# Forming the SwiGLU pairs on VectorE, out of the PSUM banks

## The edit

GpSimd formed `(tanh*x + x)*y` in SBUF with three products and sums, cast it to the high half and subtracted for the low half. Now VectorE forms `(tanh + 1)*gate` straight from the gate's bank and multiplies the result by the up bank. Each of the two operations frees its bank. ScalarE keeps the tanh, drops both copies and casts the high half; GpSimd keeps the subtraction for the low half.

```diff
 # ScalarE
-                    free, _ = evacuated(at)
-                    act.wait_ge(S("products"), tiles_in(at)[-1] + 1)
...
                     if half == 0:
+                        act.wait_ge(S("products"), tiles_in(at)[-1] + 1)
                         if g >= 2:
                             act.wait_ge(S("u_done"), g - 1)
-                        A(evA[:, g % 2, 0:cols], o, ACT.Tanh, scale=0.5 / (W_UP * H_UP))
-                        A(evX[:, g % 2, 0:cols], o, ACT.Copy, scale=0.5 / (W_UP * H_UP)).then_inc(free, 1)
+                        A(evA[:, g % 2, 0:cols], o, ACT.Tanh, scale=0.5 / (W_UP * H_UP)).then_inc(S("u_tanh"), 1)
                     else:
-                        A(evY[:, g % 2, 0:cols], o, ACT.Copy, scale=U_UP / (W_UP * H_UP)).then_inc(free, 1)
+                        act.wait_ge(*evacuated(at))
+                        A(U[:, fs[0]:fs[-1] + 1, 0, 0:NT], evY[:, g % 2, 0:cols].rearrange("p (f n) -> p f n", n=NT),
+                          ACT.Copy).then_inc(S("u_high"), 1)
 # VectorE
+                if kind == "U":
...
+                    x, y, z = (t[:, m % 2, 0:cols] for t in (evA, evX, evY))
+                    free, _ = evacuated(at)
+                    if half == 0:
+                        dve.wait_ge(S("u_tanh"), m + 1)
+                        v.scalar_tensor_tensor(y, x, 1.0, o, ALU.add, ALU.mult).then_inc(free, 1)
+                    else:
+                        dve.wait_ge(S("products"), tiles_in(at)[-1] + 1)
+                        dve.drain()
+                        v.scalar_tensor_tensor(z, y, 0.5 * U_UP / (W_UP * H_UP) ** 2, o, ALU.mult, ALU.mult
+                                               ).then_inc(free, 1)
 # GpSimd
-                    wait_evacuated(pool, "U", b, step[2] - 1)
-                    g.tensor_tensor(x, x, y, ALU.mult)
-                    pool.drain()
-                    g.tensor_tensor(x, x, y, ALU.add)
-                    pool.drain()
-                    wait_evacuated(pool, "U", b, step[2])
-                    g.tensor_tensor(x, x, z, ALU.mult)
-                    pool.drain()
-                    g.tensor_copy(hi, rows)
-                    pool.drain()
+                    rows = evY[:, m % 2, 0:cols].rearrange("p (f n) -> p f n", n=NT)
+                    pool.wait_ge(S("u_high"), m + 1)
                     g.tensor_tensor(lo, rows, hi, ALU.subtract).then_inc(S("u_done"), 1)
```

More of the change, by code:

```diff
@@ L1767, in _ @@
                     dve.drain().then_inc(S("a_picked"), 1)
+                if kind == "U":
+                    NT = f_cols(b)
+                    half, fs = u_uses(b)[step[2]]
+                    m = u_groups_before(b) + step[2] // 2
+                    cols = NT * len(fs)
+                    o = bank[USE[at] % 2][:, 0:cols]
+                    x, y, z = (t[:, m % 2, 0:cols] for t in (evA, evX, evY))
[8 more added lines that the diff above has]
+                                               ).then_inc(free, 1)
                 if kind == "IS0":
@@ L1956, in _ @@
                     cols = NT * len(fs)
-                    x, y, z = (t[:, m % 2, 0:cols] for t in (evA, evX, evY))
                     hi, lo = (U[:, fs[0]:fs[-1] + 1, s, 0:NT] for s in range(2))
-                    rows = x.rearrange("p (f n) -> p f n", n=NT)
-                    wait_evacuated(pool, "U", b, step[2] - 1)
-                    g.tensor_tensor(x, x, y, ALU.mult)
-                    pool.drain()
-                    g.tensor_tensor(x, x, y, ALU.add)
-                    pool.drain()
-                    wait_evacuated(pool, "U", b, step[2])
-                    g.tensor_tensor(x, x, z, ALU.mult)
-                    pool.drain()
-                    g.tensor_copy(hi, rows)
-                    pool.drain()
+                    rows = evY[:, m % 2, 0:cols].rearrange("p (f n) -> p f n", n=NT)
+                    pool.wait_ge(S("u_high"), m + 1)
                     g.tensor_tensor(lo, rows, hi, ALU.subtract).then_inc(S("u_done"), 1)
```

## The program it belongs to

```python
x = x + jnp.einsum('btc,cd->btd', mix, w_out_l)
h = rmsnorm(x, ffn_g)
u = jax.nn.silu(jnp.einsum('btd,df->btf', h, wg)) * jnp.einsum('btd,df->btf', h, wu)   # D_FF = 2816
return x + jnp.einsum('btf,fd->btd', u, wd)
```

## The kernel as it stood

| | |
|---|---|
| median of 3 runs | 4368.05 us (4365.05 to 4376.63) |
| the profiled execution's own time | 4378.81 us |
| its span | 4377.0 us |
| granted TensorE clock, mean | 0.866 |
| TensorE matmul, busy | 3323.5 us (76%) |
| VectorE, busy | 2340.7 us (53%) |
| ScalarE, busy | 1192.3 us (27%) |
| GpSimd, busy | 1080.5 us (25%) |
| chain of waits, by engine | TensorE 35%, VectorE 25%, issue 17%, GpSimd's sequencer 7%, ScalarE 5%, VectorE's sequencer 4%, GpSimd 3% |
| one bank's evacuation on ScalarE, 128x512 (99 each of tanh, gate copy, up copy) | medians 0.597, 0.592, 0.597 us |

### Its profile

One profiled execution on the slowest core, in us unless ns is written; L12 is line 12 of the kernel. 1 busy time (PEld: TensorE's weight loads), 2 busy tenths in 40 slices (PEclk: granted clock), 3 DMA queues, 4 the chain that ended last, 5 costly groups with the idle time before them and its releaser, 6 DMA issues.

```text
span 4377.0 us, 69019 instructions
## 1 busy us (share of the span) xinstructions
PE 3323.5 (76%) x26714; PEld 2679.7 (61%) x26714; DVE 2340.7 (53%) x5024; ACT 1192.3 (27%) x2002; POOL 1080.5 (25%) x979
## 2 busy tenths in 40 slices
PE   6958467487977896788788895788947888578687
PEld 3747345376655775676566764677636676456577
DVE  3536356834772547533983458734598254986100
ACT  2334223132322231232213241132411424012211
POOL 0142321123531143123211142111421113210142
PEclk8969778699998998999889997899979999778889
DMA  4435533244543443243322442224322143311244
GB/s 142 134 106 181 173 107 129 80 164 138 176 154 109 155 137 103 90 155 124 116 93 67 158 136 81 70 67 162 122 85 85 47 159 106 108 56 42 87 154 145
DMA packets 200730, 514.34 MB, mean 118 GB/s; under 512 B 20386, under 2 KB 79602, under 8 KB 200274
## 3 DMA queue, kind: packets, MB, share of 16 engines
q1 hardware_dynamic: 200402, 509.92, 35.8%
HBM read 443.70 MB, written 66.15 MB: 116 GB/s over the span
## 4 chain that ended last, share of the span: by engine, by line
PE 35%; DVE 25%; issue 17%; POOLq 7%; ACT 5%; DVEq 4%; POOL 3%; DMA 2%; SPq 1%; ACTq 0%
PE bank L782 8%; DVE T L1470 8%; PE bank L783 8%; PE bank L784 8%; PE bank L831 3%; DVE tries L1475 2%; DVE T L1515 2%; ACT T L1381 2%; DVE tries L1478 1%; PE bank L820 1%; POOLq L1965 1%; DVE ring L1448 1%; POOLq L1968 1%; POOLq L1963 1%; DVE tries L1472 1%
## 5 line engine op out<-in xcount | busy, mean ns | idle before, releaser
L782 PE MATMUL bank<-FR,ring 128*128 128x256 f16 (+1 forms) x4224 | 1202.4, 285 | 102.2 <-ACT ev L1353 60.3
L783 PE MATMUL bank<-FR,ring 128*128 128x256 f16 (+1 forms) x4224 | 1200.3, 284 | 0.0
L784 PE MATMUL bank<-FR,ring 128*128 128x256 f16 (+1 forms) x4224 | 1197.7, 284 | 0.0
L1470 DVE TENSOR_SCALAR_CACHE_REDUCE T<-T,tries 128x384 f16<-128x384 f32 (+13 forms) x448 | 662.2, 1478 | 37.8 <-issue 2.7
L782 PEld LDWEIGHTS bank<-FR,ring 128*128 128x128 f16 x4224 | 429.8, 102 | 182.5 <-ACT ev L1353 61.5
L807 PE MATMUL bank<-kT,q 128*128 128x256 f16 (+3 forms) x384 | 135.8, 355 | 469.5 <-DVE mx L1515 442.8
L783 PEld LDWEIGHTS bank<-FR,ring 128*128 128x128 f16 x4224 | 426.2, 101 | 75.6 <-issue 1.7
L784 PEld LDWEIGHTS bank<-FR,ring 128*128 128x128 f16 x4224 | 426.1, 101 | 75.4
L782 PE MATMUL bank<-T,ring 128*128 128x256 f16 (+3 forms) x1280 | 375.2, 293 | 105.7 <-DVE kT L1623 58.2
L831 PE MATMUL bank<-vtok,T 128*128 128x64 f32 x2176 | 340.4, 306 | 91.8 <-DVE T L1528 70.9
L1515 DVE CUSTOM_DVE_ANT_0 T<-bank,T 128x256 f32<-128x256 f32 (+3 forms) x384 | 193.8, 534 | 400.2 <-PE bank L809 295.5
(11 more groups left out here) (299 smaller groups left out, 6026.6 us busy)
## 6 DMA issues: line engine op xcount, KB each, us to landing
ring<-halves_kept SPq DMA_DIRECT2D x605, 512.0 KB, 3.5
halves_kept<-ring SPq DMA_DIRECT2D x93, 512.0 KB, 5.0
ring<-halves_kept SPq DMA_DIRECT2D x52, 384.0 KB, 3.5
kT<-in_w_gu SPq DMA_DIRECT2D x33, 512.0 KB, 5.9
kT<-in_w_in SPq DMA_DIRECT2D x18, 512.0 KB, 6.1
ikT<-in_w_gu SPq DMA_DIRECT2D x17, 512.0 KB, 6.3
T<-in_xT SPq DMA_DIRECT2D x8, 1024.0 KB, 7.2
FR<-in_xT SPq DMA_DIRECT2D x8, 1024.0 KB, 9.9
```

Of the source, the lines that this page charges most:

```text
L782: mm(o, lhs[0], rhs[0], start=first, stop=False)
L783: mm(o, lhs[0], rhs[1], start=False, stop=False)
L784: return mm(o, lhs[1], rhs[0], start=False, stop=last)
L1470: v.tensor_scalar(marks[:, 0:keys], view, cand.bitcast(F32), -float(TOPK), ALU.is_ge, ALU.add, accum_out=reach[:, 0:1])
```

## Measured

Change in run time: +0.58%.

The changed kernel took 4393.92 us (median of 8 runs, 4376.75 to 4407.1), against 4366.55 us before (8 runs, 4355.24 to 4376.63). The ratio is 1.0058, with a 95% interval of 1.0038 to 1.0079: slower by 25 us by the ratio, 27 by the medians.

What follows compares the result with a forecast made beforehand. VectorE was taken to set the pace in the attention stage. 80 us of waits, less 17 at the barrier and 20 for TensorE's clock, made some 43 us slower: 4410 us predicted, range 4320 to 4500.

Steps and rivals of the forecast that it cites:

- VectorE's stops in list order: Index scores and attention units: VectorE waits at steps U for TensorE and ScalarE, some 6 a block at 2 us, 80 us.
- ScalarE's wait for VectorE ahead of the high half: Among index scores and attention units: ScalarE also waits for VectorE before each high half; no size of its own.
- The index scores: Counted with the attention units among places where VectorE newly waits at steps U; together 80 us lost in seven blocks.
- The first search: VectorE's two added operations cost 1.5 us a pair; fewer GpSimd hits give back about 1.5 us; nearly cancels.
- The barrier: Ahead of it GpSimd's last pair shrinks from 6.1 us; gain of 2.5 us a block, 17 us in seven blocks.
- The clock: TensorE, no longer idling 25 us and more at a stretch, may keep its clock into the attention units; 20 us gained.

## Afterwards

### Why the prediction came out as it did

The prediction was 4410 us, 43 us slower, as the sum of +80 us of waits, -17 us at the barrier and -20 us by TensorE's clock, with the searches themselves even. Measured were 25 us slower (ratio 1.0058). The direction and the main cause held; two steps did not, and the total came near in part by luck.

**The main cause: VectorE's stops in list order.** The prediction said that VectorE, which used to search on while TensorE was behind, now stops at every step U (two gate tiles or two up tiles; a gate step and its up step make a pair) until TensorE and ScalarE get there. That is the cause. Each block's attention searches twice, and the second search shares VectorE with the attention units. Between the ends of the two searches, over six blocks, the time rose by 65.5 us (731.1 to 796.6). With the 16 pairs whose up half lies behind the first attention unit formed the old way and all others the new way, this stage was back at 733.1 us and the kernel took 4331.02 us, ratio 0.9911. With the old kernel and nothing but VectorE's waits at the 29 steps U behind the first unit, it took 4432.65 us, ratio 1.0145, and the stage 780.2 us: 49.1 us of growth come without any operation. One VectorE operation more at each of those 29 steps in the old kernel, with no wait, gave the stage 15.5 us. Wait and work add up to 64.6 us; that operation was not the change's own, so this is a check and no exact split. ScalarE's wait for VectorE ahead of the high half, which the prediction also charged, is not needed for the 49.1 us: the kernel with only VectorE's waits has none.

The Trainium skill, "TensorE: Matmul & The Clock Gate", section "Architectural detail: the array is 16× 32×32, not 1× 128×128", calls ScalarE and VectorE strict FIFO queues. The trace agrees: search rounds that depended on nothing stood 10.3 us behind a step U.

**The size of that term.** It was put at 6 steps a block of 2 us, among the index scores and the attention units, 80 us (6 x 2 x 7 is 84). The second searches gave 65.5 us. The waits at the 29 new operations behind the first attention unit are 78.8 us, 2.7 us a step on average, but 12 of them hold 76.0 us: about two long stops a block, of up to 10.3 us, and not six short ones.

**The index scores: a step that failed.** The prediction counted them among the places that lose. VectorE does wait there, but the stage gained 18.7 us (262.7 to 244.0). In block 7 the weighted sums of the scores, lines of the kernel before and then of the one after (busy us, mean ns, idle before):

```profile
L1754 DVE SCALAR_TENSOR_TENSOR T<-T,iw 128x512 f32<-128x512 f32 (+1 forms) x56 | 40.2, 790 | 8.5 <-ACT T L1381 8.5
```

```profile
L1754 DVE SCALAR_TENSOR_TENSOR T<-T,iw 128x512 f32<-128x512 f32 (+1 forms) x56 | 37.2, 738 | 1.2 <-ACT T L1381 1.2
```

They ran faster, and less stood idle before them, though 5.5 us of that idle time moved to the new operation. With GpSimd made to do its four operations a pair again, on results that nobody uses, this stage took 264.2 us: the gain was GpSimd's absence. In block 7 the sums then took 774 ns each and the new operation on the gate bank waited 6.7 us. The prediction had seen this effect in the search and not carried it to the scores.

**The first search: nearly even, as forecast.** Groups of VectorE in block 7's first search, where L1472 and L1478 are operations of a search round and L1779 and L1783 the change's two, before:

```profile
L1472 DVE TENSOR_TENSOR tries<-tries,bits 128x1 int32<-128x1 int32 x32 | 13.1, 408 | 0.0
...
L1478 DVE TENSOR_TENSOR tries<-tries 128x1 int32<-128x1 int32 x31 | 6.6, 211 | 2.8 <-issue 0.6
```

after:

```profile
L1478 DVE TENSOR_TENSOR tries<-tries 128x1 int32<-128x1 int32 x31 | 4.9, 159 | 2.6 <-issue 0.3
L1472 DVE TENSOR_TENSOR tries<-tries,bits 128x1 int32<-128x1 int32 x32 | 4.9, 154 | 0.0
L1783 DVE SCALAR_TENSOR_TENSOR ev<-ev,bank 128x512 f32<-128x512 f32 x5 | 3.4, 688 | 0.7
L1779 DVE SCALAR_TENSOR_TENSOR ev<-ev,bank 128x512 f32<-128x512 f32 x5 | 3.4, 688 | 0.4
```

and with the change, but GpSimd made to do four operations a pair more on results that nobody uses:

```profile
L1472 DVE TENSOR_TENSOR tries<-tries,bits 128x1 int32<-128x1 int32 x31 | 10.2, 330 | 0.0
...
L1779 DVE SCALAR_TENSOR_TENSOR ev<-ev,bank 128x512 f32<-128x512 f32 x5 | 3.4, 687 | 0.4
```

The two operations of a pair cost 1.4 us, with 0.2 us of standing, as forecast (1.5). What came back is 8.2 and 1.7 us; GpSimd formed six pairs in this search before, so it is 1.65 us a pair where 1.5 were counted. In blocks 2 and 3, where the steps U lie closer together, the first search grew by 5.8 and 3.0 us instead; over six blocks it fell by 5.8 us.

The Trainium skill, "SBUF — State Buffer", section "Who interferes with whom", says that a VectorE instruction with two SBUF inputs contends with a GpSimd instruction that reads SBUF, and that one with at most one SBUF input (outside the modes that use both ports) does not. The trace agrees: the 128x1 operations with two SBUF inputs took up to 1.20 us before and 0.15 us undisturbed, while the new operations, with one input in PSUM, took 0.687 us at the median with GpSimd idle or busy, and the 128x1 operation of a tensor with a scalar (L1475) 0.27 us throughout.

**The barrier: right.** Forecast were 2.5 us a block, 17 us in seven blocks. The stretch from the first tanh of the steps U to the index scores fell by 20.2 us in six blocks: by 2.3 to 2.5 us in each of blocks 3 to 7, and by 8.0 in block 2. Block 7's windows of it, before and then after:

```profile
3632.00:3663.60 31.60, 26.19 (x241) 23.25 (x240) 1.14 (x1) 5.05 (x9) 28.68 (x22) 0.95 0.59 187
```

```profile
3669.30:3698.40 29.10, 26.11 (x240) 23.12 (x238) 5.21 (x7) 3.67 (x6) 15.46 (x10) 1.00 0.62 201
```

GpSimd was busy in 28.68 of 31.60 us and held the stretch up: TensorE stood 5.41 us between its last product and the index scores. Now GpSimd is busy in 15.46 of 29.10 us, and TensorE in 26.11; TensorE stands 3.02 us there, for one short operation each of VectorE, ScalarE and GpSimd.

**The clock: a step that failed.** The prediction credited 20 us, since a TensorE that no longer idles through the first search would enter the units at a higher clock. Its first half held: in block 7's first search TensorE's granted clock rose from 0.79 to 0.84, and in the last 5 us of that search it was 1.00, where it had been 0.50. But it did not last into the units. TensorE then stood 16.16 us until VectorE came to the first attention unit's mask:

```profile
3868.04 0.61 PE L807 MATMUL bank<-kT,q 128*128 128x512 f16 x1 [16.16 <-DVE mx L1515]
```

Windows of the last 5 us of the search, and from 5 to 15 us behind it, before:

```profile
3817.40:3822.40 5.00, 0.00 (x0) 0.00 (x0) 4.75 (x8) 0.00 (x0) 0.00 (x0) 0.50 0.01 2
3827.40:3837.40 10.00, 0.00 (x0) 0.00 (x0) 9.69 (x5) 0.00 (x0) 0.00 (x0) 0.50 0.00 0
```

and after:

```profile
3845.60:3850.60 5.00, 5.00 (x46) 4.49 (x47) 4.76 (x8) 1.09 (x2) 1.16 (x1) 1.00 0.43 154
3855.60:3865.60 10.00, 0.00 (x0) 0.00 (x0) 9.69 (x5) 0.00 (x0) 0.00 (x0) 0.50 0.00 0
```

In the second search the clock fell in four blocks of six (0.94 to 0.89, 0.86 to 0.80, 0.85 to 0.82, 0.90 to 0.83) and rose in two. TensorE stood for more of this stage than before: 212.9 of 796.6 us, against 176.9 of 731.1. In block 3 it stood 9.92 us for a mask, and its next 128x256 matmuls took 0.42 us instead of 0.27, the lower of the two clocks, until 1749.3. The rise of 0.03 and 0.05 in blocks 5 and 7 goes with the smallest losses of the stage (4.8 and 0.8 us). What the clock alone is worth was not measured.

**How near the total came.** By stages the change measured +65.5 us (second searches), +7.5 (the attention behind them), -20.2 (ahead of the index scores), -18.7 (index scores) and -5.8 (first searches). The forecast was +80, -17 and -20. So a gain of 18.7 us that was not forecast stands where a credit of 20 us for the clock showed nowhere as such: that these two are of one size is luck. The 7.5 us behind the second searches, which the prediction did not have, hang on the same 16 pairs: with those formed the old way they were 1.6, and with VectorE's waits alone in the old kernel 9.1.

### What to carry to other kernels

When work moves to another engine, ask where in that engine's list the step will stand, and what stands behind it; here operations of 0.7 us waited 2.7 us each on average, and independent work stood behind them. Moving work can be right in one stage and wrong in another, so cut the trace into stages and change only those that gain: here the same change without 16 of its 99 pairs went from 0.6% slower to 0.9% faster. An engine that is busy a quarter of the time may still hold up its neighbour: GpSimd's four operations a pair, put back without use, took away the gain of the index scores and of the first searches.

### What the runs showed of the hardware

VectorE operations on 128x1 values with two inputs in SBUF, 0.15 us by themselves, took up to 1.20 us while a GpSimd operation of 1.27 us on SBUF ran; one with a single tensor input kept its 0.27 us. Over the 32 rounds of block 7's first search this made 9.9 us, more than the two new 128x512 operations on PSUM of five pairs, 6.8 us.
